# Loading the residual x straight into the output buffer, with five instead of three streaming buffers for the input norm

## Chip, cores and metric

One Trainium2 chip, all 8 of its cores, each with the same program on its own 1024 of the 8192 tokens. The metric is the device time of the slowest core in microseconds (us).

## What is computed

A decoder block with two mixer branches (multi-scale causal pooling, gated short convolution), an output projection with a residual, and a final RMSNorm:

```python
h = rmsnorm(x, norm_w[l])
proj = jnp.einsum('bsd,de->bse', h, w_in[l])
u_p, z_p, u_c, b_c, c_c, z_c, g_logit = jnp.split(proj, SPLIT_POINTS, axis=-1)
y_pool = causal_multiscale_pool(u_p, pool_w[l], pool_scale[l]) * jax.nn.silu(z_p)
y_conv = causal_gated_shortconv(u_c, b_c, c_c, conv_w[l], conv_b[l]) * jax.nn.silu(z_c)
ys = jnp.stack([y_pool, y_conv], axis=2)
br = jnp.einsum('bsnc,ncd->bsnd', ys, w_branch[l])
gates = jax.nn.sigmoid(g_logit.reshape(b, s, N_BRANCHES, d) + gate_b[l])
merged = jnp.sum(gates * br, axis=2)
x = x + jnp.einsum('bsd,de->bse', merged, w_out[l])
...
return rmsnorm(x, final_norm_w)
```

x is (2, 4096, 4096) float32; w_in is 4096 x 20480, w_out 4096 x 4096.

## The kernel before

Everything is held transposed: channels on the 128 partitions, in 32 chunks of 128 channels, tokens along the free axis. A core works through its 1024 tokens in two halves of T = 512 (with a halo of 16 tokens, TT = 528). Each half has these stages:

- **Norm.** `phase0` reads the 32 chunks of x twice. Pass 1 squares each chunk (ACT, L333) and adds the squares up (DVE, L335); a matmul with ones (L341) and a square root and reciprocal (L350, L351) give the scale. Pass 2 scales each chunk of x into the bf16 activations `hT` (DVE, L356). For half 0 the whole x lies in SBUF (tensor AM, loaded by L298). For half 1 each chunk is streamed twice through small buffers of the tensor P0 (L306), as the work of half 0 goes on: pass 1 is spread over the 32 steps of the merge stage of half 0, pass 2 over the 32 steps of its output stage, one chunk per `advance(1)`. `NXS` = 3 buffers rotate, so that a chunk is asked for `PF` = 2 steps before it is used.
- **Pool, convolution and merge.** 160 "units" of w_in, 4 of the pool weights and 64 of w_branch. A unit is one weight load into a ring of `NSLOT` = 5 slots (`load_unit`, L255) and a row of matmuls (`mm_unit`, L270) that accumulate in one of 6 PSUM banks used in turn. A big unit has 1024 KB of bf16 weights in SBUF and 32 matmuls.
- **Output stage.** 32 units of w_out, one for each chunk e of the output. After unit e, DVE adds the residual x and writes float32 chunk e of `XN` (L529), ACT squares it (L539), DVE adds it to a sum (L541), and in half 0 DVE then does L356 for chunk e of half 1. The residual comes in chunks of 256 KB through `NXR` = 3 buffers `xr` (L516). After the last unit a matmul with ones (L547) gives the second scale, DVE scales all 32 chunks (L555), and four stores of 2048 KB write them out (L559).

The order on each engine is the order in which the program issues its operations, and each engine's instructions run in that order. All transfers of x and of the output are issued by SP, in one row, through one hardware queue (q1 in the profile, SPq). All weight loads are issued by POOL, through the software queue (q0, POOLq), which also turns float32 into bf16.

Waits are worked out by `Prog.op`. A buffer is a range of bytes, and writing it waits for the last write and all reads of every buffer that overlaps it; the writer is then noted as the last writer of all those overlapping buffers too:

```python
        for b in wset:
            add(b.w, eng != "pe")
            for s in b.r:
                add(s, False)
...
        for b in wset:
            b.w = sig
            b.r = []
```

The tensor AM holds several layouts over the same bytes: `XN` (chunk e at byte 2048 e), `XT0` (the resident x of half 0, chunk c at byte 2112 c), `YS` (the branch outputs, bytes 0 to 32768) and the scratch tiles of the merge stage. The merged activations `MG` lie behind all of `XN`.

Of the kernel before, what the change touches and what calls it, by code (L numbers as in the profile page):

```python
# [6 lines left out]
F32 = mybir.dt.float32  # L7
# [6 lines left out]
NCH = D // 128  # L14
PWD = 2048
NPC = PWD // 128
T = 512
HALO = 16
TT = T + HALO
NHALF = 2  # L20
NSLOT = 5
NXR = 3
NXS = 3
EPS = 1e-6
WINDOWS = (2, 4, 8, 16)

# [128 lines left out]
def build_program():  # L155
    nc = bass.Bass("TRN2", target_bir_lowering=False)
    xT_d = nc.dram_tensor("xT", [NHALF, 128, NCH * TT], F32, kind="ExternalInput").ap()
# [8 lines left out]
    P = Prog()  # L166
    es = contextlib.ExitStack()
    with es:
        AM = es.enter_context(nc.sbuf_tensor("AM", [128, 24576], F32))
        Hh = es.enter_context(nc.sbuf_tensor("Hh", [128, 8448], F32))  # L170
        P0 = es.enter_context(nc.sbuf_tensor("P0", [128, 8 * TT], F32))
        S3t = es.enter_context(nc.sbuf_tensor("S3t", [128, 4 * T], F32))
        wring = [es.enter_context(nc.sbuf_tensor(f"wr{i}", [128, 4096], BF16)) for i in range(NSLOT)]
        xr = [es.enter_context(nc.sbuf_tensor(f"xr{i}", [128, T], F32)) for i in range(NXR)]
        pooled = es.enter_context(nc.sbuf_tensor("pooled", [128, 4 * T], BF16))
        prm = es.enter_context(nc.sbuf_tensor("prm_sb", [128, NPRM], F32))
        pos = es.enter_context(nc.sbuf_tensor("pos_sb", [128, NHALF * 16], F32))
# [5 lines left out]
        ps = [es.enter_context(nc.psum_tensor(f"ps{i}", [128, 512], F32)) for i in range(8)]  # L183

        sem_names = list(COMPUTE) + [f"w{i}" for i in range(NSLOT)] + [f"xl{i}" for i in range(8)] + \
            [f"xs{i}" for i in range(NXS)] + [f"xr{i}" for i in range(NXR)] + [f"o{i}" for i in range(4)] + \
            ["prm", "pos"]
        sems = {n: es.enter_context(nc.semaphore(n)) for n in sem_names}
        block = es.enter_context(nc.Block())
# [1 line left out]
        rAM, rH, rP0, rS3 = Region("AM"), Region("H"), Region("P0"), Region("S3")  # L191

        def f32view(t, blo, n):
            return t[:, blo // 4:blo // 4 + n]
# [4 lines left out]
        XN = [f32view(AM, e * 2048, T) for e in range(NCH)]  # L199
        b_xn = [Buf(f"xn{e}", rAM, e * 2048, (e + 1) * 2048) for e in range(NCH)]  # L200
# [18 lines left out]
            return hT_all[:, c * TT + lo:c * TT + hi]  # L219
        b_hT = [Buf(f"hT{c}", rH, c * 1056, (c + 1) * 1056) for c in range(NCH)]  # L220

        P0t = [f32view(P0, i * 2112, TT) for i in range(8)]
        b_P0 = [Buf(f"P0_{i}", rP0, i * 2112, (i + 1) * 2112) for i in range(8)]
        S3 = [f32view(S3t, i * 2048, T) for i in range(4)]
        b_S3 = [Buf(f"S3_{i}", rS3, i * 2048, (i + 1) * 2048) for i in range(4)]

        b_slot = [Buf(f"slot{i}") for i in range(NSLOT)]
        b_xr = [Buf(f"xr{i}") for i in range(NXR)]
        b_pooled = [Buf(f"pooled{i}") for i in range(4)]
        b_prm, b_pos, b_invc, b_ones, b_tmp16 = Buf("prm"), Buf("pos"), Buf("invc"), Buf("ones"), Buf("tmp16")  # L230
        b_saveU = [Buf(f"saveU{j}") for j in range(NPC)]
# [1 line left out]
        b_bank = [Buf(f"bank{i}") for i in range(8)]  # L233
# [48 lines left out]
        for hf in range(NHALF):  # L282
            for g, w in enumerate(WINDOWS):
                o = (hf * 4 + g) * 16
                P.op("dve", lambda v, o=o, hf=hf, w=w: v.tensor_scalar(
                    out=invc[:, o:o + 16], in0=pos[:, hf * 16:(hf + 1) * 16], scalar1=float(w), scalar2=None,
# [1 line left out]
        P.op("dve", lambda v: v.reciprocal(out=invc[:], in_=invc[:]), reads=[b_invc], writes=[b_invc])  # L288

        def phase0(hf, resident):  # L290
            SQ, bSQ = [P0t[3], P0t[4]], [b_P0[3], b_P0[4]]
            ACC, bACC = P0t[5], b_P0[5]
            RSA, bRSA = P0t[6], b_P0[6]
            RSB, bRSB = P0t[7], b_P0[7]
            if resident:
                for cg in range(8):
                    lo, hi = cg * 4 * TT, (cg + 1) * 4 * TT
                    P.op("sp", lambda e, lo=lo, hi=hi: e.dma_start(out=AM[:, lo:hi], in_=xT_d[hf][:, lo:hi]),  # L298
                         writes=b_xt0[cg * 4:(cg + 1) * 4], dma_sem=f"xl{cg}")
            PF = NXS - 1  # L300
            scnt = [0]

            def issue_load(c):
                i = scnt[0] % NXS
                scnt[0] += 1
                P.op("sp", lambda e, i=i, c=c: e.dma_start(out=P0t[i], in_=xT_d[hf][:, c * TT:(c + 1) * TT]),  # L306
                     writes=[b_P0[i]], dma_sem=f"xs{i}")
                return i

            pend = []  # L310

            def start_pass():
                if not resident:
                    for c in range(PF):
                        pend.append(issue_load(c))

            def get_x(c):
                if resident:
                    return XT0[c], b_xt0[c]
                if c + PF < NCH:  # L320
                    pend.append(issue_load(c + PF))
                i = pend.pop(0)
                return P0t[i], b_P0[i]

            start_pass()
            for c in range(NCH):
                xt, bxt = get_x(c)
                if c == 0:
                    P.op("act", lambda a, xt=xt: a.activation(out=ACC, in_=xt, func=AF.Square),
                         reads=[bxt], writes=[bACC])  # L330
                else:
                    q = c % 2
                    P.op("act", lambda a, xt=xt, q=q: a.activation(out=SQ[q], in_=xt, func=AF.Square),  # L333
                         reads=[bxt], writes=[bSQ[q]])
                    P.op("dve", lambda v, q=q: v.tensor_tensor(out=ACC, in0=ACC, in1=SQ[q], op=ALU.add),  # L335
                         reads=[bACC, bSQ[q]], writes=[bACC])
                yield
            bk0, hb0 = next_bank(), next_hs()

            def fn(t):  # L340
                t.matmul(ps[bk0][:, 0:T], ones[:], ACC[:, HALO:TT], start=True, stop=True)  # L341
                return t.matmul(ps[hb0][:, 0:HALO], ones[:], ACC[:, 0:HALO], start=True, stop=True)
            P.op("pe", fn, reads=[b_ones, bACC], writes=[b_bank[bk0], b_bank[hb0]])
            P.op("dve", lambda v: v.tensor_scalar(out=RSA[:, HALO:TT], in0=ps[bk0][:, 0:T], scalar1=1.0 / D,
                                                 scalar2=EPS, op0=ALU.mult, op1=ALU.add),
                 reads=[b_bank[bk0]], writes=[bRSA])
            P.op("dve", lambda v: v.tensor_scalar(out=RSA[:, 0:HALO], in0=ps[hb0][:, 0:HALO], scalar1=1.0 / D,
                                                 scalar2=EPS, op0=ALU.mult, op1=ALU.add),
                 reads=[b_bank[hb0]], writes=[bRSA])
            P.op("act", lambda a: a.activation(out=RSB, in_=RSA, func=AF.Sqrt), reads=[bRSA], writes=[bRSB])  # L350
            P.op("dve", lambda v: v.reciprocal(out=RSA, in_=RSB), reads=[bRSB], writes=[bRSA])  # L351
            yield
            start_pass()
            for c in range(NCH):
                xt, bxt = get_x(c)
                P.op("dve", lambda v, c=c, xt=xt: v.scalar_tensor_tensor(  # L356
                    out=hT(c), in0=xt, scalar=pcol(PC_NORMW + c), in1=RSA, op0=ALU.mult, op1=ALU.mult),
                    reads=[bxt, bRSA, b_prm], writes=[b_hT[c]])
                yield
# [5 lines left out]
        for hf in range(NHALF):  # L365
# [48 lines left out]
            for g in range(4):  # L414
                w = WINDOWS[g]
                L = g + 1
                for jj in range(4):
# [4 lines left out]
                    bk, hs = win_unit(j, first)  # L422
                    P.op("act", lambda a, bk=bk, U=U: a.activation(out=U[:, HALO:TT], in_=ps[bk][:, 0:T], func=AF.Copy),
                         reads=[b_bank[bk]], writes=[bU])
# [85 lines left out]
                advance(1)  # L510
            advance(1)

            def xr_load(e, hf=hf):
                i = e % NXR
                lo = e * TT + HALO
                P.op("sp", lambda q, i=i, lo=lo: q.dma_start(out=xr[i][:], in_=xT_d[hf][:, lo:lo + T]),  # L516
                     writes=[b_xr[i]], dma_sem=f"xr{i}")

            for e in range(NXR):
                xr_load(e)  # L520
            mg_rhs = [MG[k] for k in range(NCH)]
            SQ3, bSQ3 = [S3[0], S3[1]], [b_S3[0], b_S3[1]]
            ACC3, bACC3 = S3[2], b_S3[2]
# [2 lines left out]
            for e in range(NCH):  # L526
                s = load_unit(wo_d[e], 4096)
                bk, _ = mm_unit(s, NCH, mg_rhs, b_mg)
                P.op("dve", lambda v, bk=bk, e=e: v.tensor_tensor(out=XN[e], in0=ps[bk][:, 0:T], in1=xr[e % NXR][:],  # L529
                                                                  op=ALU.add),  # L530
                     reads=[b_bank[bk], b_xr[e % NXR]], writes=[b_xn[e]])
                if e + NXR < NCH:
                    xr_load(e + NXR)
                if e == 0:
                    P.op("act", lambda a, e=e: a.activation(out=ACC3, in_=XN[e], func=AF.Square),
                         reads=[b_xn[e]], writes=[bACC3])
                else:
                    q = e % 2
                    P.op("act", lambda a, e=e, q=q: a.activation(out=SQ3[q], in_=XN[e], func=AF.Square),  # L539
                         reads=[b_xn[e]], writes=[bSQ3[q]])  # L540
                    P.op("dve", lambda v, q=q: v.tensor_tensor(out=ACC3, in0=ACC3, in1=SQ3[q], op=ALU.add),  # L541
                         reads=[bACC3, bSQ3[q]], writes=[bACC3])
                advance(1)
# [89 lines left out]
```

How the kernel before makes its waits and increments, by code:

```python
            def body(e):  # L133
                for waits, fn, sig in ops:
                    for key, val in waits:
                        e.wait_ge(sems[key], tr(key, val))
                    ins = fn(e)
                    if sig[0] in COMPUTE:
                        if sig[1] in ranks[eng]:
                            ins.then_inc(sems[eng], 1)
                    else:
                        ins.then_inc(sems[sig[0]], 16)
                if eng == "sp":
                    for key, val in final_waits:
                        e.wait_ge(sems[key], tr(key, val))
```

## Time and profile before

| | |
|---|---|
| time, median of 2 runs | 3364.85 us (3363.91 to 3365.79) |
| the profiled execution's own time | 3365.35 us |
| its span on the slowest core (core 0) | 3363.8 us |
| spans of the 8 cores | 3356.9 to 3363.8 us |
| granted TensorE clock, mean | 0.986 to 0.987 on all cores |
| PE busy | 3180.3 us, 95% of the span, 16012 matmuls |
| DVE, ACT, POOL busy | 603.3, 293.2, 348.9 us |
| queue q0 (weights) | 473.99 MB, 87.7% of the 16 DMA engines' time |
| queue q1 (x and the output) | 59.64 MB, 6.1% |

How to read it: PE, the matmul engine, works nearly all the time, so what counts are its few idle stretches and what ended them. The profile gives for each engine and instruction group the busy time, the idle time before it and what released it (a semaphore from another engine, or a DMA that landed). The output stage of half 0 lies between 1465 and 1736 us of the span, that of half 1 between 3097 and 3321 us. The tables by stretch give, beside the busy times, the granted clock, the mean busy share of the 16 DMA engines and the rate in GB/s.

### The profile page before, as it was taken

How to read it: one execution, taken by the hardware profiler on the slowest of the kernel's cores; microseconds unless marked ns; L12 is line 12 of the kernel's file. 1: busy time of each engine (PE TensorE's matmuls, PEld its weight loads, DVE VectorE, ACT ScalarE, POOL GpSimd, SP SyncE). 2: the span in 40 equal slices, each digit the busy share in tenths (PEclk: the TensorE clock that was granted, in tenths of full speed). 3: DMA queues.
4: the chain of work that ended last, by engine and by line, in shares of the span. 5: the costliest groups of instructions: out<-in, count | busy, mean ns of one | idle time of the engine just before them, and what ended most of it. 6: DMA issues, size and time to landing. Idle time of an engine off the chain costs nothing.

```text
span 3363.8 us, 38671 instructions; the slowest of 8 cores (3356.9 to 3363.8 us)
## 1 busy us (share of the span) xinstructions
PE 3180.3 (95%) x16012; PEld 1454.3 (43%) x16012; DVE 603.3 (18%) x928; ACT 293.2 (9%) x507; POOL 348.9 (10%) x524
## 2 busy tenths in 40 slices
PE   0999999999999999999858999999999999999994
PEld 0444444444444444444323444444444444444442
DVE  6111111211111111122241111212100000001224
ACT  2100000101000000000001000000000000000000
POOL 0010101101111111111000111011011111111110
PEclk9999999999999999999979999999999999999997
DMA  7798989898999999999979999999999999999995
GB/s 167 121 150 142 150 143 146 148 153 138 165 166 166 165 166 166 170 174 197 197 162 200 167 151 160 146 160 145 149 149 154 152 153 150 154 154 153 185 186 156
DMA packets 145228, 536.09 MB, mean 159 GB/s; under 512 B 10784, under 2 KB 10912, under 8 KB 143008
## 3 DMA queue, kind: packets, MB, share of 16 engines
q0 software_dynamic: 124032, 473.99, 87.7%
q1 hardware_dynamic: 21024, 59.64, 6.1%
q8 instruction: 129, 2.11, 0.3%
q14 instruction: 43, 0.35, 0.0%
HBM read 990.77 MB, written 16.78 MB: 300 GB/s over the span
## 4 chain that ended last, share of the span: by engine, by line
PE 86%; DMA 10%; DVE 2%; issue 1%; SPq 0%; ACT 0%; DVEq 0%; ACTq 0%; POOLq 0%
PE ps L270 86%; DMA P<-xT 7%; DMA AM<-xT 1%; DMA wr<-win 1%; DMA wr<-wo 1%; DVE AM L555 1%; DVE Hh L356 1%; PE ps L272 0%; DVE AM L529 0%; DVE P L335 0%; PE ps L547 0%; SPq L516 0%; PE ps L341 0%; DVE P L351 0%; DVE S3t L552 0%
## 5 line engine op out<-in xcount | busy, mean ns | idle before, releaser
L270 PE MATMUL ps<-Hh,wr 128*128 128x512 bf16 x10240 | 2268.3, 379 | 39.3 <-DVE Hh L356 27.6
L270 PEld LDWEIGHTS ps<-Hh,wr 128*128 128x128 bf16 x10240 | 998.4, 98 | 1255.0 <-issue 52.3
L270 PE MATMUL ps<-AM,wr 128*128 128x512 bf16 x4096 | 898.8, 379 | 14.8 <-DMA wr<-wo 12.9
L270 PEld LDWEIGHTS ps<-AM,wr 128*128 128x128 bf16 x4096 | 399.8, 98 | 503.1 <-issue 25.1
L255 POOL DMA_DIRECT2D wr<-win x320 | 228.2, 713 | 1899.0 <-PE ps L270 1436.8
L272 PE MATMUL ps<-Hh,wr 128*128 128x16 bf16 x1536 | 261.7, 170 | 0.0
L502 DVE TENSOR_TENSOR AM<-ps,AM 128x512 f32<-128x512 f32 x64 | 44.3, 692 | 991.9 <-PE ps L270 991.9
L272 PEld LDWEIGHTS ps<-Hh,wr 128*128 128x128 bf16 x1536 | 146.8, 96 | 2.2
L386 DVE TENSOR_TENSOR AM<-ps,AM 128x512 f32<-128x512 f32 x32 | 22.1, 692 | 634.8 <-PE ps L272 326.0
L255 POOL DMA_DIRECT2D wr<-wbr x128 | 70.4, 550 | 587.9 <-PE ps L270 572.1
L493 ACT ACTIVATE AM<-ps,prm_sb 128x512 f32<-128x512 f32 x64 | 44.0, 687 | 799.0 <-PE ps L270 799.0
L255 POOL DMA_DIRECT2D wr<-wo x64 | 45.7, 713 | 393.2 <-PE ps L270 362.9
L497 ACT ACTIVATE AM<-ps,prm_sb 128x512 f32<-128x512 f32 x64 | 44.0, 687 | 393.7 <-PE ps L270 393.7
L539 ACT ACTIVATE S3t<-AM 128x512 f32<-128x512 f32 x62 | 39.0, 629 | 434.7 <-DVE AM L529 434.7
L506 DVE TENSOR_TENSOR AM<-ps,AM 128x512 f32<-128x512 f32 x64 | 44.3, 692 | 176.4 <-PE ps L270 176.4
L529 DVE TENSOR_TENSOR AM<-ps,xr 128x512 f32<-128x512 f32 x64 | 44.0, 688 | 155.5 <-PE ps L270 155.5
L411 DVE TENSOR_TENSOR AM<-AM 128x512 bf16<-128x512 f32 x32 | 22.2, 692 | 219.0 <-ACT AM L409 219.0
L356 DVE SCALAR_TENSOR_TENSOR Hh<-P,prm_sb 128x528 bf16<-128x528 f32 x32 | 24.6, 768 | 169.1 <-DMA P<-xT 169.1
L341 PE MATMUL ps<-P,ones 128*128 128x512 f32 x4 | 3.5, 960 | 53.6 <-DVE P L335 53.6
L541 DVE TENSOR_TENSOR S3t<-S3t 128x512 f32<-128x512 f32 x62 | 42.9, 692 | 54.7 <-ACT S3t L539 54.7
L409 ACT ACTIVATE AM<-ps 128x512 f32<-128x512 f32 x32 | 19.1, 597 | 376.0 <-PE ps L270 376.0
L555 DVE SCALAR_TENSOR_TENSOR AM<-AM,prm_sb,S3t 128x512 f32<-128x512 f32 x64 | 47.9, 751 | 6.5
(55 smaller groups left out, 525.8 us busy)
## 6 DMA issues: line engine op xcount, KB each, us to landing
wr<-win POOLq DMA_DIRECT2D x320, 1024.0 KB, 10.9
wr<-wbr POOLq DMA_DIRECT2D x128, 512.0 KB, 7.7
wr<-wo POOLq DMA_DIRECT2D x64, 1024.0 KB, 23.0
P<-xT SPq DMA_DIRECT2D x64, 264.0 KB, 10.9
xr<-xT SPq DMA_DIRECT2D x64, 256.0 KB, 13.6
outT<-AM SPq DMA_DIRECT2D x8, 2048.0 KB, 12.0
AM<-xT SPq DMA_DIRECT2D x8, 1056.0 KB, 5.0
wr<-pw POOLq DMA_DIRECT2D x8, 512.0 KB, 7.3
```

The costliest lines, as they stand in the source:

```text
L255: P.op("pool", lambda g, dst=dst, src_ap=src_ap: g.dma_start(out=dst, in_=src_ap, max_dma_last_dim=8192), reads=rd, writes=[b_slot[s]], dm ...
L270: ins = t.matmul(bank_ap, w_ap, rhs_main[k], start=(k == 0), stop=(k == K - 1))
L272: ins = t.matmul(hs_ap, w_ap, halo_rhs[k], start=(k == 0), stop=(k == K - 1))
L356: P.op("dve", lambda v, c=c, xt=xt: v.scalar_tensor_tensor(out=hT(c), in0=xt, scalar=pcol(PC_NORMW + c), in1=RSA, op0=ALU.mult, op1=ALU.mult),
L493: P.op("act", lambda a, bk=bk, G0=G0, m=m: a.activation(out=G0, in_=ps[bk][:, 0:T], func=AF.Sigmoid, bias=pcol(PC_GB0 + m)), reads=[b_bank ...
L497: P.op("act", lambda a, bk=bk, G1=G1, m=m: a.activation(out=G1, in_=ps[bk][:, 0:T], func=AF.Sigmoid, bias=pcol(PC_GB1 + m)), reads=[b_bank ...
L502: P.op("dve", lambda v, bk=bk, G0=G0: v.tensor_tensor(out=G0, in0=ps[bk][:, 0:T], in1=G0, op=ALU.mult), reads=[b_bank[bk], bG0], writes=[bG0])
L506: P.op("dve", lambda v, bk=bk, G1=G1: v.tensor_tensor(out=G1, in0=ps[bk][:, 0:T], in1=G1, op=ALU.mult), reads=[b_bank[bk], bG1], writes=[bG1])
L529: P.op("dve", lambda v, bk=bk, e=e: v.tensor_tensor(out=XN[e], in0=ps[bk][:, 0:T], in1=xr[e % NXR][:], op=ALU.add), reads=[b_bank[bk], b_x ...
L539: P.op("act", lambda a, e=e, q=q: a.activation(out=SQ3[q], in_=XN[e], func=AF.Square), reads=[b_xn[e]], writes=[bSQ3[q]])
L541: P.op("dve", lambda v, q=q: v.tensor_tensor(out=ACC3, in0=ACC3, in1=SQ3[q], op=ALU.add), reads=[bACC3, bSQ3[q]], writes=[bACC3])
L555: P.op("dve", lambda v, e=e: v.scalar_tensor_tensor(out=XN[e], in0=XN[e], scalar=pcol(PC_FNW + e), in1=RS3, op0=ALU.mult, op1=ALU.mult), r ...
```

## The change

The three `xr` buffers go. The residual x of a half is loaded by 8 transfers of 4 chunks each straight into `XN`, ahead of the output stage, and L529 (L525 after the change) adds the matmul result to it in place. With the space, the streaming buffers of `phase0` become 5, so a chunk is asked for 4 steps ahead, and the first four loads of pass 2 are issued before the generator's `yield` instead of after it.

```diff
-NXR = 3
-NXS = 3
+NXS = 5
+NP0 = NXS + 5
...
-        P0 = es.enter_context(nc.sbuf_tensor("P0", [128, 8 * TT], F32))
+        P0 = es.enter_context(nc.sbuf_tensor("P0", [128, NP0 * TT], F32))
...
-        xr = [es.enter_context(nc.sbuf_tensor(f"xr{i}", [128, T], F32)) for i in range(NXR)]
...
             P.op("dve", lambda v: v.reciprocal(out=RSA, in_=RSB), reads=[bRSB], writes=[bRSA])
+            start_pass()
             yield
-            start_pass()
             for c in range(NCH):
...
-            def xr_load(e, hf=hf):
-                i = e % NXR
-                lo = e * TT + HALO
-                P.op("sp", lambda q, i=i, lo=lo: q.dma_start(out=xr[i][:], in_=xT_d[hf][:, lo:lo + T]),
-                     writes=[b_xr[i]], dma_sem=f"xr{i}")
-
-            for e in range(NXR):
-                xr_load(e)
+            for eg in range(8):
+                e0 = eg * 4
+                src = xT_d[hf][:, e0 * TT:(e0 + 4) * TT].rearrange("p (c t) -> p c t", t=TT)[:, :, HALO:TT]
+                dst = AM[:, e0 * T:(e0 + 4) * T].rearrange("p (c t) -> p c t", t=T)
+                P.op("sp", lambda q, src=src, dst=dst: q.dma_start(out=dst, in_=src),
+                     writes=b_xn[e0:e0 + 4], dma_sem=f"xr{eg}")
...
-                P.op("dve", lambda v, bk=bk, e=e: v.tensor_tensor(out=XN[e], in0=ps[bk][:, 0:T], in1=xr[e % NXR][:],
+                P.op("dve", lambda v, bk=bk, e=e: v.tensor_tensor(out=XN[e], in0=ps[bk][:, 0:T], in1=XN[e],
                                                                   op=ALU.add),
-                     reads=[b_bank[bk], b_xr[e % NXR]], writes=[b_xn[e]])
-                if e + NXR < NCH:
-                    xr_load(e + NXR)
+                     reads=[b_bank[bk], b_xn[e]], writes=[b_xn[e]])
```

The squares, sums and scales of `phase0` move from P0 buffers 3 to 7 to buffers 5 to 9; the semaphores xr0 to xr7 take the place of three. Line numbers after the change are lower by 2 in `phase0` and the stages behind it, and by 4 to 6 from the output stage on.

SP at the start of the output stage of half 0, before. xr0 to xr2 are the residual buffers and their semaphores, P0 the streaming buffers with semaphores xs0 to xs2; the first row is the last load of pass 1:

```order
L306 DMA P0<-xT 128x528 [waits xs1,act]
L516 DMA xr0<-xT 128x512
L516 DMA xr1<-xT 128x512
L516 DMA xr2<-xT 128x512
L516 DMA xr0<-xT 128x512 [waits xr0,dve]
L306 DMA P0<-xT 128x528 [waits xs2,act]
L306 DMA P0<-xT 128x528 [waits xs0,act]
L306 DMA P0<-xT 128x528 [waits xs1,act]
L516 DMA xr1<-xT 128x512 [waits xr1,dve]
L306 DMA P0<-xT 128x528 [waits xs2]
L516 DMA xr2<-xT 128x512 [waits xr2,dve]
L306 DMA P0<-xT 128x528 [waits xs0]
```

The last four rows go on alternating, a residual chunk and a streamed chunk, to the end of the stage. The same place after the change; AM<-xT 128x4x512 is a residual load of four chunks:

```order
L304 DMA P0<-xT 128x528 [waits xs0,act]
L515 DMA AM<-xT 128x4x512 [waits pe]
L515 DMA AM<-xT 128x4x512 [waits dve,xr0]
L515 DMA AM<-xT 128x4x512 [waits pe,xr1]
L515 DMA AM<-xT 128x4x512 [waits dve,xr2]
L515 DMA AM<-xT 128x4x512 [waits xr3]
L515 DMA AM<-xT 128x4x512 [waits dve,xr4]
L515 DMA AM<-xT 128x4x512 [waits xr5]
L515 DMA AM<-xT 128x4x512 [waits xr6,xl7,w0]
L304 DMA P0<-xT 128x528 [waits xs1,act]
L304 DMA P0<-xT 128x528 [waits xs2,dve]
```

The first row is now the fourth load of pass 2 (chunk 3). Behind it come all eight residual loads, and only then the load of chunk 4 of pass 2 and the others. Each residual load but the first waits on the semaphore of the one before it, since an `XT0` range lies across the border between their bytes.

DVE in the first steps of the output stage of half 0, before. A triple of rows belongs to one chunk: residual add, sum of squares, scaling of pass 2:

```order
L529 TENSOR_TENSOR AM<-ps4,xr2 128x512 [waits pe,xr2,dve]
L541 TENSOR_TENSOR S3t<-S3t 128x512 [waits dve,act]
L356 SCALAR_TENSOR_TENSOR Hh<-P0,prm_sb 128x528 [waits xs1]
L529 TENSOR_TENSOR AM<-ps5,xr0 128x512 [waits pe,xr0,dve]
L541 TENSOR_TENSOR S3t<-S3t 128x512 [waits dve,act]
L356 SCALAR_TENSOR_TENSOR Hh<-P0,prm_sb 128x528 [waits xs2]
```

And after, chunks 3 to 5:

```order
L525 TENSOR_TENSOR AM<-ps5,AM 128x512 [waits pe,dve,xr1]
L535 TENSOR_TENSOR S3t<-S3t 128x512 [waits dve,act]
L354 SCALAR_TENSOR_TENSOR Hh<-P0,prm_sb 128x528 [waits xs0]
L525 TENSOR_TENSOR AM<-ps0,AM 128x512 [waits pe,dve]
L535 TENSOR_TENSOR S3t<-S3t 128x512 [waits dve,act]
L354 SCALAR_TENSOR_TENSOR Hh<-P0,prm_sb 128x528 [waits xs1]
L525 TENSOR_TENSOR AM<-ps1,AM 128x512 [waits pe,dve]
```

The rows and their number are the same; the adds no longer wait for a residual buffer each, but chunks 3, 7, 11 and so on wait for the next group's load (xr1, xr2, ...). The row with xs1 is chunk 4 of pass 2.

## Rows read from the trace of the kernel before

**Rows 1.** Matmuls in order of time, output stage of half 0 and behind it.

```profile
1465.69 118.82 PE L270 MATMUL ps<-AM,wr 128*128 128x512 bf16 x544
1584.72 7.07 PE L270 MATMUL ps<-AM,wr 128*128 128x512 bf16 x32 [0.21 <-DMA wr<-wo]
...
1696.01 7.07 PE L270 MATMUL ps<-AM,wr 128*128 128x512 bf16 x32 [1.08 <-DMA wr<-wo]
1735.59 2.05 PE L547 MATMUL ps<-S3t,ones 128*128 128x512 f32 x2 [32.51 <-DVE S3t L541]
1737.43 43.52 PE L270 MATMUL ps<-Hh,wr 128*128 128x512 bf16 x192
```

**Rows 2.** DVE and SP's queue in order of time, 1600 to 1660 us.

```profile
1607.98 0.68 DVE L529 TENSOR_TENSOR AM<-ps,xr 128x512 f32<-128x512 f32 x1
...
1609.18 0.37 SPq L306 DMA_DIRECT2D P<-xT  x1
...
1632.22 0.77 DVE L356 SCALAR_TENSOR_TENSOR Hh<-P,prm_sb 128x528 bf16<-128x528 f32 x1 [5.81 <-DMA P<-xT]
...
1632.91 0.68 DVE L529 TENSOR_TENSOR AM<-ps,xr 128x512 f32<-128x512 f32 x1
```

**Rows 3.** Who waited for whom, 1430 to 1830 us: total us, times, longest.

```profile
DVE Hh L356 <- DMA P<-xT: 169.1, 31, 13.5
```

**Rows 4.** Busy times by stretch, then clock, DMA share, GB/s.

```profile
1630.00:1680.00 50.00, 44.67 (x203) 19.21 (x201) 12.36 (x18) 3.78 (x6) 4.28 (x6) 1.00 1.02 197
1680.00:1720.00 40.00, 21.20 (x96) 9.16 (x96) 10.09 (x15) 3.15 (x5) 2.85 (x4) 0.84 1.02 196
1720.00:1760.00 40.00, 24.41 (x98) 10.57 (x99) 24.33 (x31) 1.89 (x3) 1.43 (x2) 0.73 0.55 115
```

**Rows 5.** DMA queues, 1630 to 1680 us: packets, MB, share; issues with median us to landing.

```profile
q0 software_dynamic: 1724, 6.65, 77.9%
q1 hardware_dynamic: 1721, 3.19, 24.0%
...
P<-xT SPq DMA_DIRECT2D x6, 264.0 KB, 23.1
```

**Rows 6.** DMA queues, 1830 to 1880 us (weights alone).

```profile
q0 software_dynamic: 2159, 8.32, 103.7%
```

**Rows 7.** DMA queues, 3150 to 3200 us (output stage of half 1).

```profile
q0 software_dynamic: 1890, 7.29, 87.6%
q1 hardware_dynamic: 1043, 1.91, 13.9%
```

**Rows 8.** Chain that ended last, first and last of the 8 loads at the start: start, us.

```profile
1.98 7.74 DMA AM<-xT
...
41.04 4.85 DMA AM<-xT
```

**Rows 9.** Engines in order of time, end of the merge stage of half 0.

```profile
1455.54 0.63 ACT L333 ACTIVATE P<-P 128x528 f32<-128x528 f32 x1
...
1458.48 0.69 DVE L502 TENSOR_TENSOR AM<-ps,AM 128x512 f32<-128x512 f32 x1 [15.16 <-PE ps L270]
...
1461.94 0.69 DVE L506 TENSOR_TENSOR AM<-ps,AM 128x512 f32<-128x512 f32 x1 [2.76 <-PE ps L270]
...
1465.69 64.64 PE L270 MATMUL ps<-AM,wr 128*128 128x512 bf16 x293
1474.55 0.69 DVE L529 TENSOR_TENSOR AM<-ps,xr 128x512 f32<-128x512 f32 x1 [1.98 <-PE ps L270]
```

**Rows 10.** SP's queue, 1770 to 1775 us: the first residual loads of half 1.

```profile
1770.41 1.42 SPq L516 DMA_DIRECT2D xr<-xT  x3
```

**Rows 11.** Matmuls in order of time, output stage of half 1.

```profile
3096.85 200.60 PE L270 MATMUL ps<-AM,wr 128*128 128x512 bf16 x928 [1.81 <-DVE AM L508]
3297.88 20.88 PE L270 MATMUL ps<-AM,wr 128*128 128x512 bf16 x96 [0.43 <-DMA wr<-wo]
3321.49 1.86 PE L547 MATMUL ps<-S3t,ones 128*128 128x512 f32 x2 [2.73 <-DVE S3t L541]
```

More of the change, by code:

```diff
@@ L185, in build_program @@
         sem_names = list(COMPUTE) + [f"w{i}" for i in range(NSLOT)] + [f"xl{i}" for i in range(8)] + \
-            [f"xs{i}" for i in range(NXS)] + [f"xr{i}" for i in range(NXR)] + [f"o{i}" for i in range(4)] + \
+            [f"xs{i}" for i in range(NXS)] + [f"xr{i}" for i in range(8)] + [f"o{i}" for i in range(4)] + \
             ["prm", "pos"]
@@ L220, in build_program @@
         b_hT = [Buf(f"hT{c}", rH, c * 1056, (c + 1) * 1056) for c in range(NCH)]
-        P0t = [f32view(P0, i * 2112, TT) for i in range(8)]
-        b_P0 = [Buf(f"P0_{i}", rP0, i * 2112, (i + 1) * 2112) for i in range(8)]
+        P0t = [f32view(P0, i * 2112, TT) for i in range(NP0)]
+        b_P0 = [Buf(f"P0_{i}", rP0, i * 2112, (i + 1) * 2112) for i in range(NP0)]
         S3 = [f32view(S3t, i * 2048, T) for i in range(4)]
@@ L227, in build_program @@
         b_slot = [Buf(f"slot{i}") for i in range(NSLOT)]
-        b_xr = [Buf(f"xr{i}") for i in range(NXR)]
         b_pooled = [Buf(f"pooled{i}") for i in range(4)]
@@ L290, in phase0 @@
         def phase0(hf, resident):
[L291 to L294, printed above, removed]
+            SQ, bSQ = [P0t[NXS], P0t[NXS + 1]], [b_P0[NXS], b_P0[NXS + 1]]
+            ACC, bACC = P0t[NXS + 2], b_P0[NXS + 2]
+            RSA, bRSA = P0t[NXS + 3], b_P0[NXS + 3]
+            RSB, bRSB = P0t[NXS + 4], b_P0[NXS + 4]
             if resident:
```

## Prediction

> **What bounds the kernel now.** I read the page first: PE is busy for 95% of the span, so only its idle stretches can be won. I then read the matmuls in order of time, to find those stretches. One is the end of the output stage of half 0 [rows 1]: 17 units run without a wait (118.82 us, 6.99 us each with a slow first one), the next 15 each wait a little for their weights, the last one starts at 1696.01, and then PE stands for 32.51 us until DVE's last L541. The timeline of DVE and SP says why DVE is late [rows 2]: an add L529 at 1607.98 lets SP issue a streamed chunk at 1609.18, L356 gets it at 1632.22, and the add three chunks on follows at 1632.91. So three chunks take 24.93 us, 8.3 us each, where a unit of matmuls needs 6.91 (200.60 us for 29 units, [rows 11]). The waits agree: DVE waited 169.1 us for streamed chunks [rows 3].
>
> The table by stretch shows that this is not a mere matter of looking further ahead [rows 4]: in the stage the 16 DMA engines are busy for a share of 1.02 at 197 GB/s. The queue counts of one stretch [rows 5] show how they share: 1724 packets of weights and 1721 of x in the same 50 us, one for one. A unit of weights is 256 pieces of 4096 B plus 16 completions, 272 packets, so the weights come at 1724/272 = 6.34 units in 50 us, 7.9 us per unit, slower than PE eats them. With nothing on q1 it is 2159 packets, 6.3 us per unit [rows 6]; with one x transfer per unit it is 1890, 7.2 us per unit [rows 7]. A streamed chunk takes 23.1 us to land [rows 5]: at 34.4 x packets per us that is the time of 5.5 transfers of 144 packets, so it mostly stands behind others in its own queue.
>
> **The change, part by part.**
>
> *The adds.* L529 becomes L525 with the same shapes, 64 times; the second input lies in AM instead of xr. No row has exactly this read, but L502 (PSUM and AM, 0.69 us, [rows 9]) is the same operation and L529 takes 0.68 to 0.69. I take 0.
>
> *The first four streamed chunks.* Their buffers come free with L333 in the merge stage, the last of which starts at 1455.54 [rows 9], so chunks 0 to 3 of pass 2 are in SBUF before 1465. DVE no longer waits for them.
>
> *The eight residual loads.* They bring 1024 KB each, as many bytes as before but in front. By their rows in the order, SP issues each only when the one before it has landed. A load has 4 x 128 pieces, 528 packets with completions. While the weights' queue is busy, packets go one for one, 1721 in 50 us [rows 5], so 528 take 15.3 us. Landing, semaphore and issue come on top: q1 is then empty. I bound that gap from both sides, 0 us and 5.4 us (the whole period of a load that had the engines to itself: (41.04+4.85-1.98)/8 = 5.5 for 128 larger pieces, [rows 8]), and take 2: a period of 17.3 us. The first load needs the matmuls on the low half of YS, done at about 1458.5 [rows 9].
>
> *What queues behind them.* The load of chunk 4 stands on SP behind the eighth residual load. The DVE row of chunk 4 (L354) stands in front of the add of chunk 5, and that add frees the PSUM bank that unit 11 needs (6 banks). So PE runs units 0 to 10, from 1465.69 [rows 9] to 1465.69 + 1.2 (slow first unit) + 11 x 6.91 = 1542.9, and stops until chunk 4 has landed. When is that? The weights go on until all 5 slots (units 11 to 15) are full. Unit 17's weights arrived at 1584.72 in the old run, at 7.9 us per unit [rows 1], so unit 15's at 1568.9; the gaps between the residual loads give the weights a little more, so 1567. Until then (1567 - 1458.5)/17.3 = 6.3 residual loads are in. The other 1.7 have the engines to themselves: 5.5 us each [rows 8], 9.4 us, and chunk 4 about 1.2: landing at 1577.6. L354 and L525 take 0.77 + 0.69 [rows 2, 9]: unit 11 starts at 1579.1, a new stall of 36 us. Chunks 5 to 8 follow chunk 4 at once (their buffers are free), DVE needs about 2.9 us per chunk and catches up, and with one x transfer per unit the weights come at 7.2 us against 6.91, covered by five full slots. So the last 21 units take 145.1 us, to 1724.2, and the scale's matmul (L541, L547 before) follows 2.7 us later, as it does where DVE keeps up [rows 11]: 1726.9 against 1735.59 [rows 1], **-8.7 us**. The range of this term: with a gap of 0 chunk 4 comes about 4 us sooner, with 5.4 about 6 us later.
>
> *The clock.* After a stop, units run slower. The 6 units after the old stall took 43.52 us [rows 1] against 41.46, 2.1 us more; the granted clock in that stretch is a mean of 0.73 [rows 4], between the levels of 1.2 and 2.4 GHz. The new stall pays that 2.1, the old place still pays some 1.2 (as the 17 units after the short stop at 1465 did: 118.82 less 17 x 6.91, [rows 1]), and the old 2.1 goes: **+1.2 us**.
>
> *The boundary.* Behind the stage everything moves up together: the stores (four of 2048 KB) and the first weights of half 1 collide as before. What goes are three residual loads, issued at 1770.41 behind the stores [rows 10], 432 packets that shared the engines with weights PE was waiting for. An x packet costs 16/34.4 - 16/43.2 = 0.095 us of one engine [rows 5, 6], over 16 engines 2.6 us. Between 0 and 2.6 I take **-1.5 us**.
>
> *Half 1.* There is no pass 2, so DVE and the banks are safe: the adds 4g+3 wait for load g+1, due at about 3092 + 17.3 (g+2), while PE is done with them at 3124 + 27.6 g; only the first can be 2 or 3 us late. But the weights come at 7.9 us per unit in the 15.3 us of sharing and 6.3 in the 2 us between, 7.7 on average, for 138 us, 18 units: they fall back 18 x 0.79 = 14 us. The lead at the start is worth 29 x (7.2 - 6.91) = 8.4 us if the wait of 0.43 us at unit 29 [rows 11] shows it used up, or 17 x (7.9 - 6.91) = 16.8 us by half 0, where the first wait came at unit 17 [rows 1]. The loss is 0 to 6 us, at the end of the eight loads; behind them weights come at 6.3 and PE alone decides. I take **+4 us**.
>
> Sum: -8.7 + 1.2 - 1.5 + 4 = -5.0 us. The profiled execution took 3365.35 us (span 3363.8), which gives 3360.3; the median is 0.5 lower, so 3360.
>
> *A rule against a row.* Packets of the two queues go one for one [rows 5], and I assume that this holds when an x transfer has 32 pieces per engine instead of 8. The Trainium skill, "DMA: Bandwidth & Descriptors", section "Queues, rings and completion order", says that a DMA engine takes turns between its queues but drains a whole packet of about 9 to 17 descriptors from one before it switches. The old run's equal counts do not show that grouping, though a transfer with only 8 pieces per engine could hide it; it is the ground for a rival below, whose numbers come from rows.
>
> **The rivals.**
>
> *Each turn of the x queue moves more than one piece* (the four pieces of a partition are neighbours in SBUF). For it: no row shows such a transfer. Against it: all the equal counts. With two per turn, a turn costs 16/43.2 + 2 x 0.095 = 0.56 us of an engine: x at 57 packets/us, a load in 9.3 + 2 us, all eight by 1549, chunk 4 at 1551; weights at 9.5 us per unit while shared, 8.8 on average, for 90 us fall back 10 x 1.9 = 19 us, more than the lead. PE stops some 8 us before unit 11, the rest runs at the weights' 7.2 us (21 units, 151 us): 1552.5 + 151 + 2.7 = 1706, -29; half 1 loses 7; clock and boundary as above: -22 us, **3343**.
>
> *Nothing moves.* The bytes of the stage are the same and the engines are full. At 34.4 packets/us the 64 transfers of x (9216 packets) take 268 us, 1463 to 1731, whatever their order. For it: the share of 1.02. Against it: in the new stall the weights are quiet and x goes three times as fast, and four chunks moved ahead. **3365**.
>
> *Slower: chunk 4 comes later than I think.* The mechanism is the same row on SP behind eight loads in turn, but with the full period of 17.3 us for all of them, if the weights' queue does not fall quiet at 1567 or x alone goes no faster than beside weights. Then the eighth lands at 1458.5 + 138 = 1597, chunk 4 at 1601, unit 11 starts at 1602.5, and the stage ends at 1750.3, +14.7; half 1 loses 8, clock +1.2: +24, **3389**. It decides against the change from a landing of chunk 4 after about 1583. Against it: rows 8, where loads alone took 5.5 us.
>
> **How the numbers follow.** Forecast 0.52, more per turn 0.16, nothing moves 0.14, slower 0.18. The likeliest case by itself runs from 3351 to 3370 (gap 0 to 5.4, half 1 0 to +8, boundary). The range 3338 to 3388 takes in the first rival and nearly all of the last. A difference of 2%, about what a measurement of this kernel can tell from no change, is 67 us. To win that, all of the old 32.51 and as much again would have to go, while PE's busy time stands; to lose it chunk 4 would have to come another 60 us later. So within 2%: 0.94; faster 0.02, slower 0.04.
>
> **What would show it.** Right: matmuls without a break from 1465.7 to about 1543, a stop of some 36 us before unit 11 released by DVE's L525, and no stop of note before L541's matmul; eight AM<-xT issues on SPq some 17 us apart, the last two or three 5 to 6 apart; chunk 4's L354 at about 1578; short waits for wr<-wo near unit 17 to 20 in half 1. Wrong: residual loads 10 us apart or less beside weights (the first rival); no stop at unit 11; a stop past 1590; or a half 1 whose output stage is longer by over 10 us than the 224.6 us from 3096.85 to 3321.49.

## The result, and the profile after

The change made the kernel slower. The ratio of its time to that of the kernel before is 1.021, interval 1.017 to 1.024; the median of all its runs is 3466.64 us against 3365.46, and the profiled execution took 3425.91 us (span 3424.4) against 3365.35. Some executions on this chip are disturbed on one die and lift a median; the ratios leave them out, the experiments are told by the profiled executions' own times, and for e8, whose profiled execution was such a one, the median stands beside it and its rows are those of a core of the other die. The forecast was 3360 us, with a range up to 3388, and a chance of 0.94 on a change of less than 2%; the interval is clear of no change, but lies on both sides of 2%.

The page after; its first rows are the busy times, then the shares of the chain, and one group of matmuls with its idle time:

```profile
PE 3178.4 (93%) x16012; PEld 1456.3 (43%) x16012; DVE 603.2 (18%) x928; ACT 293.4 (9%) x507; POOL 348.9 (10%) x524
...
PE 92%; DMA 6%; DVE 2%; issue 0%; ACT 0%; SPq 0%; DVEq 0%; ACTq 0%; POOLq 0%
PE ps L268 91%; DMA AM<-xT 5%; DMA wr<-win 1%; DVE AM L549 1%; DVE Hh L354 1%; PE ps L270 0%; DVE P L333 0%; DVE P L349 0%; DVE S3t L546 0%; PE ps L541 0%; PE ps L339 0%; DVE S3t L535 0%; DVE AM L525 0%; ACT L545 0%; ACT S3t L533 0%
...
L268 PE MATMUL ps<-AM,wr 128*128 128x512 bf16 x4096 | 899.3, 380 | 108.5 <-DMA AM<-xT 108.5
```

PE does the same 3178 us of work. The last row says where the time went: its matmuls on AM stood idle for 108.5 us, all of it for loads of x into AM. The matmuls in order of time show two stops, one at the first unit of each output stage; the first rows answer to [rows 1], the last two to [rows 11]:

```profile
1465.69 0.45 PE L340 MATMUL ps<-P,ones 128*128 128x16 f32 x2
1519.46 223.96 PE L268 MATMUL ps<-AM,wr 128*128 128x512 bf16 x1024 [53.32 <-DMA AM<-xT]
1746.01 1.10 PE L541 MATMUL ps<-S3t,ones 128*128 128x512 f32 x2 [2.59 <-DVE S3t L535]
1746.94 43.29 PE L268 MATMUL ps<-Hh,wr 128*128 128x512 bf16 x192
...
3156.67 222.86 PE L268 MATMUL ps<-AM,wr 128*128 128x512 bf16 x1024 [55.16 <-DMA AM<-xT]
3382.12 2.05 PE L541 MATMUL ps<-S3t,ones 128*128 128x512 f32 x2 [2.58 <-DVE S3t L535]
```

Unit 0 should have started at 1465.7 and starts at 1519.46. After that all 32 units of a half run without a single wait. In half 0 unit 0 is 53.8 us late, and most of that is given back: the 32.51 us stop and the short waits for weights of [rows 1] are gone, and the scale's matmul comes at 1746.01 instead of 1735.59, +10.4 us. Of this the boundary returns 3.9: half 1's stage is reached at 3156.67 - 55.16 = 3101.5, against 3096.85 - 1.81 = 3095.0. Half 1 had nothing to give back. Its stop adds 54 us, and its scale's matmul is 60.6 us late (3382.12 against 3321.49), which is the whole difference of the profiled executions.

The chain that ended last shows what unit 0 waited for (start, us):

```profile
1458.06 21.78 DMA AM<-xT
...
1479.91 6.87 DMA AM<-xT
...
1508.51 4.90 DMA AM<-xT
...
1513.57 5.75 DMA AM<-xT
...
1519.46 10.72 PE ps L268 x36
```

Unit 0 starts when the eighth residual load lands, although it reads only MG and its weights. The order of the changed kernel has it written out: the first matmul of the output stage is `MATMUL ps2<-AM,wr3 128x512 [waits w3,xr7]` in half 0 and `[waits w3,dve,xr7]` in half 1. No PE row of the kernel before waits on an xr semaphore.

**The theory.** Chunk 31 of `XT0` lies at bytes 65472 to 67584 of AM. It overlaps XN chunk 31 in front and MG chunks 0 and 1 behind. `Prog.op` notes the writer of a buffer in all that overlap it. So the eighth load, which writes XN 28 to 31, becomes the last writer of XT0 chunk 31, a layout that nobody uses any more. Unit 0 reads MG, looks through what overlaps MG, finds that writer and waits for it. The bytes that it reads were never touched. The rival: eight loads in a row are too much traffic and PE would starve without that wait.

### The profile page after: what moved, and what is told of

It is laid out like the page before. It is cut to its first block, busy times and chain, and to the rows that moved or that the text cites. A ratio compares the mean times of both kernels' runs of the same rounds, so it can differ in the third digit from the quotient of the medians.

```text
span 3424.4 us, 38510 instructions; the slowest of 8 cores (3419.4 to 3424.4 us)
## 1 busy us (share of the span) xinstructions
PE 3178.4 (93%) x16012; PEld 1456.3 (43%) x16012; DVE 603.2 (18%) x928; ACT 293.4 (9%) x507; POOL 348.9 (10%) x524
## 4 chain that ended last, share of the span: by engine, by line
PE 92%; DMA 6%; DVE 2%; issue 0%; ACT 0%; SPq 0%; DVEq 0%; ACTq 0%; POOLq 0%
PE ps L268 91%; DMA AM<-xT 5%; DMA wr<-win 1%; DVE AM L549 1%; DVE Hh L354 1%; PE ps L270 0%; DVE P L333 0%; DVE P L349 0%; DVE S3t L546 0%; PE ps L541 0%; PE ps L339 0%; DVE S3t L535 0%; DVE AM L525 0%; ACT L545 0%; ACT S3t L533 0%
## 5 line engine op out<-in xcount | busy, mean ns | idle before, releaser
L268 PE MATMUL ps<-AM,wr 128*128 128x512 bf16 x4096 | 899.3, 380 | 108.5 <-DMA AM<-xT 108.5
L500 DVE TENSOR_TENSOR AM<-ps,AM 128x512 f32<-128x512 f32 x64 | 44.3, 692 | 992.0 <-PE ps L268 992.0
L384 DVE TENSOR_TENSOR AM<-ps,AM 128x512 f32<-128x512 f32 x32 | 22.1, 692 | 632.1 <-PE ps L270 326.0
L525 DVE TENSOR_TENSOR AM<-ps,AM 128x512 f32<-128x512 f32 x64 | 44.3, 692 | 388.8 <-PE ps L268 388.8
L504 DVE TENSOR_TENSOR AM<-ps,AM 128x512 f32<-128x512 f32 x64 | 44.3, 692 | 176.4 <-PE ps L268 176.4
L333 DVE TENSOR_TENSOR P<-P 128x528 f32<-128x528 f32 x62 | 43.7, 705 | 22.6 <-ACT P L331 18.2
```

Source lines behind the costliest of these rows:

```text
L268: ins = t.matmul(bank_ap, w_ap, rhs_main[k], start=(k == 0), stop=(k == K - 1))
L500: P.op("dve", lambda v, bk=bk, G0=G0: v.tensor_tensor(out=G0, in0=ps[bk][:, 0:T], in1=G0, op=ALU.mult), reads=[b_bank[bk], bG0], writes=[bG0])
L504: P.op("dve", lambda v, bk=bk, G1=G1: v.tensor_tensor(out=G1, in0=ps[bk][:, 0:T], in1=G1, op=ALU.mult), reads=[b_bank[bk], bG1], writes=[bG1])
```

## The experiments

| run | its edit | own time of the profiled execution, us | ratio to before, interval |
|---|---|---|---|
| changed kernel | | 3425.91 | 1.0208 (1.0173 to 1.0244) |
| e1_mg_free | XT0 31 and MG unlinked | 3362.88 | 1.0001 (0.9990 to 1.0013) |
| e2_unlinked | all XT0 unlinked | 3358.86 | 0.9987 (0.9977 to 0.9998) |
| e4_direct_only | deepening undone | 3424.75 | 1.0188 (1.0167 to 1.0210) |
| e5_spread | as e2, loads spread | 3346.52 | 0.9956 (0.9940 to 0.9972) |
| e3_four_two | before, 4 and 2 buffers | 3367.88 | 1.0007 (0.9994 to 1.0021) |
| e7_free_three | e1 and e4 together | 3370.88 | 1.0025 (1.0009 to 1.0040) |
| e6_by_chunk | as e2, 32 small loads | 3357.41 | 0.9980 (0.9968 to 0.9992) |
| e8_exact | exact notes in `Prog.op` | 3381.74 (median 3348.96) | 0.9959 (0.9945 to 0.9974) |
| e9_exact_spread | e5's loads, exact notes | 3340.82 | 0.9941 (0.9924 to 0.9958) |
| e10_exact_chunk | e6's loads, exact notes | 3335.88 | 0.9929 (0.9911 to 0.9946) |

**e1_mg_free: the false wait alone.** The pair of overlaps is struck from the bookkeeping after the merge stage. Loads, their order and all arithmetic stay.

```diff
+            for m in range(NCH):
+                if b_mg[m] in b_xt0[NCH - 1].aliases:
+                    b_xt0[NCH - 1].aliases.remove(b_mg[m])
+                    b_mg[m].aliases.remove(b_xt0[NCH - 1])
             for eg in range(8):
```

> The changed kernel, with one false dependency taken out: the XT0 chunk 31 and the first MG chunks no longer count as overlapping once the merge stage is over. Theory A (PE's first output unit waits for the eighth residual load only because of that bookkeeping): PE starts unit 0 at about 1465 us, the 53 us and 55 us stops are gone, a stop of 25 to 45 us stands before unit 11 of half 0 instead (chunk 4 of pass 2 stands behind the eight loads), half 1 has next to none; time 3350 to 3380 us. Theory B (the burst of eight loads itself starves PE): the stops stay, or weights are late by as much, and the time stays at 3415 to 3435 us.

The matmuls of its output stages in order of time:

```profile
1465.49 77.82 PE L268 MATMUL ps<-AM,wr 128*128 128x512 bf16 x352
1582.64 148.11 PE L268 MATMUL ps<-AM,wr 128*128 128x512 bf16 x672 [39.34 <-DVE AM L529]
1733.34 1.10 PE L545 MATMUL ps<-S3t,ones 128*128 128x512 f32 x2 [2.58 <-DVE S3t L539]
...
3088.43 103.96 PE L268 MATMUL ps<-AM,wr 128*128 128x512 bf16 x480 [1.81 <-DVE AM L506]
...
3319.10 2.02 PE L545 MATMUL ps<-S3t,ones 128*128 128x512 f32 x2 [2.58 <-DVE S3t L539]
```

Both stops at unit 0 are gone, and with them 63 us. Exactly 352 matmuls, 11 units, run before a stop of 39.34 us that DVE's add ends: the mechanism that the prediction described. Four lines of bookkeeping carry the whole loss. The burst by itself costs little: in half 1 the stage is 3319.10 - 3088.43 = 230.7 us long instead of 224.6 [rows 11], with short waits from unit 15 on, nearly all for weights.

**e2_unlinked: the loads' waits for each other.** All XT0 ranges are struck.

```diff
+            for bx in b_xt0:
+                for o in bx.aliases:
+                    o.aliases.remove(bx)
+                bx.aliases = []
             for eg in range(8):
```

> As the run before it, and in addition the residual loads no longer wait for one another (all XT0 ranges leave the bookkeeping after the merge stage; only the last three still wait, for scratch tiles that lie across their borders). Theory A: the first five loads stand in the queue back to back, so chunk 4 of pass 2 lands a few us sooner: 0 to 8 us faster than the run before it, 3345 to 3375 us. If an x transfer with four pieces per partition gets more than its turn beside the weights, the loads are 10 us apart or less, and PE waits for weights in the first units. Theory B: 3415 us or more.

It is 4 us below e1. The first five loads no longer wait for one another. SP issues three of them within 3.81 us, and is then held for 14.8 us by the issue of each of the next two, where the other issues of the row take 0.4 to 0.7 us. The chain of e1 has a load every 21.4 us while the weights are busy, and every 5.1 us once they are quiet; in that of e2 the sixth load is issued when the fifth has landed, (1542.60 - 1457.80)/5 = 17.0 us per load:

```profile
1458.62 21.46 DMA AM<-xT
1480.15 21.27 DMA AM<-xT
...
1563.21 5.02 DMA AM<-xT
1568.30 4.98 DMA AM<-xT
```

```profile
1461.24 0.37 SPq L519
...
1461.70 14.81 SPq L519
...
1476.56 14.77 SPq L519
...
1542.60 21.65 DMA AM<-xT
```

The queue counts of 1480 to 1530 us, e1 and then e2, say why:

```profile
q0 software_dynamic: 1875, 7.23, 84.8%
q1 hardware_dynamic: 1155, 2.30, 17.0%
```

```profile
q0 software_dynamic: 1709, 6.55, 77.4%
q1 hardware_dynamic: 1708, 3.40, 23.8%
```

With several loads of four pieces per partition in the queue (e2), x and weights still go one packet for one. When each load waits for the one before it (e1), 21.4 - 17.0 = 4.4 us are lost per load. This rules out the first rival of the prediction, with its loads 10 us apart.

Equal counts by themselves would also fit groups of equal size on both sides. The packets' start times in the same stretch of e2's trace do not: of 1597 weight pieces of 4096 B, 1533 have an x packet that starts in the same 6 ns at their end (15 to 21 ns before the recorded end), and another weight packet starts there no more often than at any other moment (302 times, against 226 to 328 in other slots of 6 ns nearby). So a turn moves one piece. The Trainium skill, "DMA: Bandwidth & Descriptors", section "Queues, rings and completion order", says that an engine drains a packet of about 9 to 17 descriptors from one queue before it switches. This trace does not agree.

**e4_direct_only: is the deepening to blame?** `NXS = 3` and `start_pass()` behind the `yield` again.

> The changed kernel with three streaming buffers again and the first loads of pass 2 behind the yield, as before: only the direct loading of the residual is left of the change. Theory A: PE still waits for the eighth load in both halves, so the time is that of the changed kernel, 3415 to 3440 us. If the deeper streaming had anything to do with the loss, it comes down below 3400 us.

1.019 against 1.021, with intervals that overlap: the loss belongs to the direct loads. The stop is the same:

```profile
1519.54 222.71 PE L268 MATMUL ps<-AM,wr 128*128 128x512 bf16 x1024 [53.66 <-DMA AM<-xT]
```

**e3_four_two: the deepening in the kernel before.**

```diff
-NXR = 3
-NXS = 3
+NXR = 2
+NXS = 4
+NP0 = NXS + 5
...
```

> The kernel before with 4 streaming and 2 residual buffers (SBUF has no room for 5 and 3): the deepening by itself, one step of it. Theory A (the chunks are late because they stand in a full queue of x behind each other, and the engines are full): one chunk more in flight waits one place longer, so the time stays within 8 us of the kernel before. Theory B (looking two chunks ahead is too short): DVE's wait of 169 us for streamed chunks drops by a third or more and the time falls by 10 us or more.

No difference in time. DVE's wait for streamed chunks went, but not the waiting: it moved to the other stream of the same queue, and the stop before the scale's matmul is 35.74 us instead of 32.51.

```profile
1739.43 2.04 PE L548 MATMUL ps<-S3t,ones 128*128 128x512 f32 x2 [35.74 <-DVE S3t L542]
...
DVE AM L530 <- DMA xr<-xT: 158.4, 28, 7.9
```

The run gave one stream a buffer and took one from the other, so it does not say what a deeper pair would do.

**e7_free_three: where the second stop comes from.** e1's edit, with the three streaming buffers of e4.

> The run without the false dependency of unit 0, but with three streaming buffers and the first loads of pass 2 behind the eight residual loads. Then chunk 0 of pass 2 holds back the adds from chunk 1 on, so PE should stop before unit 7 instead of unit 11, at about 1515 us; the weights fall quiet sooner, the loads then need 5.1 us each, and the stop lasts 40 to 55 us: 3362 to 3380 us. If the stop before unit 11 had another cause than the row of loads on SP, it stays before unit 11.

```profile
1465.24 49.35 PE L268 MATMUL ps<-AM,wr 128*128 128x512 bf16 x219 [0.22 <-issue]
1558.84 174.84 PE L268 MATMUL ps<-AM,wr 128*128 128x512 bf16 x784 [44.24 <-DVE AM L529]
```

The stop moved to unit 7 (219 records of 224 matmuls, a few are missing), as it should if the first streamed chunk behind the eight loads holds back DVE's next add and six banks are all that PE has in hand. This is what the deepening does for the direct loads: it moves the stop by four units and saves about 8 us (3370.88 against 3362.88). Only 2.9 of them are there at the scale's matmul of half 0 (1736.26 against 1733.34); by the start of half 1's stage it is 8.2 (3096.64 against 3088.43).

**e5_spread: the loads spread over the stage.** XT0 is struck as in e2; two loads stand ahead of the stage, and load g+2 follows unit 4g.

```diff
+            for eg in range(2):
+                res_load(eg)
...
                 bk, _ = mm_unit(s, NCH, mg_rhs, b_mg)
+                if e % 4 == 0 and e // 4 + 2 < 8:
+                    res_load(e // 4 + 2)
```

> The XT0 ranges leave the bookkeeping, and the residual loads are spread: two ahead of the output stage, load g+2 at chunk 4g. Theory A: no stop at unit 0, none at unit 11, and DVE no longer waits on streamed chunks for 169 us; in half 0 weights and x share the engines and PE waits in short pieces, so the 32.5 us stop of the kernel before is gone: 3325 to 3350 us, faster than both kernels. Theory B (the x traffic costs the same wherever it stands): 3360 us or more.

0.9956, the first version faster than both kernels. No stop stands before the scale's matmul, which comes 25.5 us sooner than in [rows 1]:

```profile
1700.52 7.07 PE L268 MATMUL ps<-AM,wr 128*128 128x512 bf16 x31 [0.50 <-DMA wr<-wo]
1710.10 2.05 PE L551 MATMUL ps<-S3t,ones 128*128 128x512 f32 x2 [2.52 <-DVE S3t L545]
```

Most of the units before it wait 0.3 to 2.1 us each, nearly all for weights, and the table by stretch has the engines at a share of 1.01. Over the whole run 18.8 us are left of those 25.5; half 1's stage takes 229.5 us (3305.70 - 3076.18), 4.9 more than before, and the boundary costs another 4.8 us; 3.0 us come back behind the last scale's matmul, which no run explains. The five streaming buffers of the change are in e5; no run has the spread loads with three, so what the deepening adds here is open.

**e6_by_chunk: smaller loads, a miss.** 32 loads of 256 KB, `res_load(e + 4)` at chunk e.

> The XT0 ranges leave the bookkeeping, and the residual goes straight into XN in 32 loads of one chunk (256 KB), four ahead of the output stage and the load of chunk e+4 at chunk e. Against the run with spread loads of four chunks: half 1's output stage should come back to about 225 us from the 230 it takes there, since no burst of x stands beside the weights; half 0 is bound by the engines and stays. 3337 to 3347 us. If the burst size does not matter, it is the same as the spread run, 3346 to 3349 us.

3357.41, neither of the two expected outcomes: the old stop before the scale's matmul is back, and DVE waits for residual loads.

```profile
1732.25 2.05 PE L549 MATMUL ps<-S3t,ones 128*128 128x512 f32 x2 [29.76 <-DVE S3t L543]
...
DVE AM L533 <- DMA AM<-xT: 102.4, 15, 12.6
```

Its order says that from chunk 17 to chunk 30 SP's load of a chunk waits for the load before it: the scratch tiles of the merge stage lie across the borders of XN chunks and pass the note on, as XT0 did. One residual load at a time is then in flight.

**e8_exact, e9_exact_spread, e10_exact_chunk: the note itself.** One edit in `Prog.op`. Overlapping buffers are still looked through, but a write is noted only where it was made:

```diff
-        for b in wset:
+        for b in writes:
             b.w = sig
             b.r = []
```

e8 is the changed kernel with this edit and nothing else; e9 has the loads of e5, e10 those of e6.

> The changed kernel as it is, with one edit in Prog.op: a write is noted in the written buffers alone and no longer in everything that overlaps them (overlapping buffers are still looked through at every read and write). If the sticky note on overlapping buffers is the whole cause, this alone takes away both the 53 us and the 55 us stop and the row of waits between the loads: within 5 us of the run with the XT0 ranges out of the bookkeeping (3359 us), with the stop before unit 11 of half 0 still there, since the order on SP is the same. If something else holds unit 0, the time stays above 3400 us.

> The spread loads of four chunks with that same edit in Prog.op in place of taking XT0 out of the bookkeeping: the last loads no longer wait for one another either. In half 0 the engines are full anyway, so 0 to 6 us below the spread run: 3341 to 3349 us.

> The residual in 32 loads of one chunk, four ahead, with that edit in Prog.op. In the earlier run by chunk, from chunk 16 on every load still waited for the one before it (a scratch tile across the border), and the 29.8 us stop before the scale matmul stayed. If those waits were its cause, the stop is gone here and the time falls from 3357.6 to 3338 to 3350 us; if four chunks ahead are too few beside the weights, the stop stays and the time is within 4 us of 3357.

The changed kernel with this one line is at 0.9959. It has no stop at unit 0 and keeps the one before unit 11, here on core 3:

```profile
1569.56 146.80 PE L268 MATMUL ps<-AM,wr 128*128 128x512 bf16 x672 [36.51 <-DVE AM L525]
```

That is 10 us better than I expected, and the gain is at the very start. SP issues the eight loads of x for half 0 within 5.61 us instead of 39.67, since these too had waited for one another by notes passed between neighbouring ranges; the first matmul of the norm comes at 40.44 us instead of 51.60 after the change (51.21 before, with the same row of loads as in [rows 8]). SP's queue in the first 90 us, after and then e8 (core 3), with e8's first matmul:

```profile
1.96 39.67 SPq L296 DMA_DIRECT2D AM<-xT  x8
```

```profile
1.97 5.61 SPq L296 DMA_DIRECT2D AM<-xT  x8
...
40.44 2.05 PE L339 MATMUL ps<-P,ones 128*128 128x512 f32 x2 [40.44 <-DVE P L333]
```

e9 is at 3340.82, at the lower end of what was expected, but not for its reason: it starts 11 us sooner and ends half 0's stage only 3 us sooner than e5 (scale's matmul at 1707.07 and 1710.10), so the stage itself gained nothing and lost 8 us. e10 is at 3335.88, the best of all and 2 us under the range expected: 0.9929, 24 us below before in the medians (3337.54 against 3361.34 on that chip), 11 of them from the start. Its stop before the scale's matmul is 9.96 us instead of 29.76, so most of the stop in e6 was the false wait. DVE still waits 57 us for residual loads there; whether four chunks ahead are too few beside full engines was not tried.

## Why the prediction was wrong

**The step that failed** is the start of unit 0 in "So PE runs units 0 to 10, from 1465.69", and for half 1 "DVE and the banks are safe" as the only things to be looked at: a wait of PE itself had no term in the sum. The runs showed one of 53.32 us in half 0 and 55.16 us in half 1, and e1 took both away. I read the changed order of SP and DVE and saw there that XT0 ties the loads to one another and the adds 4g+3 to the next load. I did not read the rows of PE, and took for granted that the matmuls' inputs had not changed. They had not, but their waits had. The row [waits w3,xr7] stood in the order and would have given the sum: eight loads in turn before unit 0 in both halves. By the prediction's own numbers that is one or two loads beside weights, 17.3 us each, and the others alone at 5.5 us: 55.8 or 67.6 us from 1458.5, so unit 0 at 1514 to 1526, a stop of 49 to 60 us; half 0 returns most of it, half 1 nothing.

**No rival covered it.** The slower one had the right ingredient, a row of loads in turn on SP, at the wrong customer: it let DVE wait in half 0, not PE in both.

**What was right and what was mis-sized**, as e1 shows with the false wait taken out:

| step | forecast | e1_mg_free |
|---|---|---|
| stop before unit 11, end of it | 36 us, 1579.1 | 39.3 us, 1582.6 |
| scale's matmul of half 0 | 1726.9 | 1733.3 |
| from there to half 1's stage, against before | -1.5 us | 3088.43 - 3096.85 + 2.25 = -6.2 us |
| half 1's stage, against before | +4 us | +6.0 us |
| own time | 3360.3 us | 3362.9 us |

Two terms were mis-sized and nearly cancel: at the scale's matmul of half 0 the forecast had -8.7 us and e1 has -2.3, at the boundary it had -1.5 and e1 has -6.2. That the sum came within 3 us of e1 is in part luck. Behind the first: the period of a load beside weights is 21.4 us, not 17.3: the gap between loads in turn is 4.4 us, not 2, near the upper end of 5.4, and a load without gaps takes 17.0, not 15.3. The last 21 units took 148.1 us instead of 145.1; the clock's term had 1.2 in all. The boundary returned four times what I took, and no run shows which part of it.

**"Nothing moves"** came out as the time of e1 (ratio 1.0001), but not for its reason: the stage was rearranged, and gains and losses balance.

**The stop of 32.51 us** could be won. As I read the runs, it had two causes at once: engines that are full in that stage, which e5 and e10 leave as they are, and chunks that reach DVE one latency at a time. Spreading the residual in a way that lets it run ahead removes the second: in e5 the stop is gone with the engines at a share of 1.01. How the gain divides between the order of the loads and the deeper streaming was not tested.

## What to carry to other kernels

When a change alters what a transfer writes, read the waits of every engine, the busiest first, and not only of the engines whose instructions changed: here PE's code was untouched and its wait was new. A dependency tracker that marks overlapping buffers as written passes waits on through layouts that nobody uses any more; noting a write only in its own buffer, and looking through the overlaps at each use, keeps every true order (whoever touches a byte still looks at all buffers that hold it) and by itself turned 1.021 into 0.996, some 11 us of that at the start of the kernel. A stop that the rest of a stage can give back (half 0, 53 us for 10) costs its full length in a stage that is already dense (half 1, 55 us for 54).

## What the runs showed of the hardware

- Two queues with work share the 16 DMA engines packet for packet, in both shapes of x transfer that were run: 1709 to 1708 packets in 50 us with loads of 32 pieces per engine (e2), 1724 to 1721 with 8 [rows 5].
- The same load of 1024 KB takes 4.9 to 5.9 us with the engines to itself (the later loads of the chains after the change and of e1), 17.0 us when several stand in the queue beside weights (e2) and 21.4 us beside weights when each is issued only after the one before it landed (e1).
- An issue can hold its engine: with three loads of 1024 KB issued within 3.81 us beside weights, SP's next two issues took 14.81 and 14.77 us instead of 0.4 to 0.7 (e2).
- PE's own busy time did not move by 0.1% over the change (3180.3 and 3178.4 us), while its stops went from one of 32.5 to two of 53.3 and 55.2 us.
